# First projection of the second block: four of its 24 weight tiles taken earlier, the beta and alpha logits after them

### What does this kernel compute?

```python
# end of the first block
ff = silu(gate) * up @ w_down
h = h + rms_norm(ff, ln_post_ffn)

# start of the second block; x is h without the meta tokens
h = _rmsnorm(x, norm1)            # x * rsqrt(mean(x*x) + eps) * norm1
proj = h @ w_in                   # a_q, a_k, a_v (24 tiles of 128 channels), a_beta, a_alpha, ...
qkv = causal_conv_silu([a_q, a_k, a_v], conv_a)
beta = sigmoid(a_beta)
log_alpha = -exp(a_log) * softplus(a_alpha + dt_bias)
```

### What does the change do?

TensorE takes the first two of the 24 tiles beside `add_normed`, depth by depth, from the state times the norm's gain without its root (ScalarE makes its upper part before the square, VectorE its lower part in `add_normed`); VectorE multiplies these two tiles by the root after their evacuation. The next two tiles are taken depth by depth beside `normalise`, the fourth into a bank of its own; the lower parts of their weights are made inside `normalise`. The beta and alpha logits come behind the four tiles, the other 20 tiles after those. In the loops of ScalarE and VectorE the first two turns have no weight work, and `beside` keeps its code and place.

```diff
@@ -443,6 +443,7 @@
         T_BANKS, X_BANKS, TURN_BANKS = (0, 1, 6), (2, 3, 7), (4, 5)
         KK_BANKS, KQ_BANKS = (4, 7), (5, 6)
+        FOURTH_BANK = 3
         outb, squares = (w_hi_f[:, i, :, :].rearrange("p a b -> p (a b)") for i in range(2))
         hdot = sb("hdot", [P, UV])
@@ -778,7 +779,22 @@
                     last.then_inc(chunk_done, 1)
             last_sums(squares2)
-            sum_squares(squares2)
+
+            def two_tiles(out_banks, with_squares):
+
+                both = [take(), take()]
+                for k in range(DT):
+                    if with_squares:
+                        sum_tile(y1[:, :, META:L], k)
+                    count["norm"] += 1
+                    pe.wait_ge(norm_ready, count["norm"])
+                    for b, w in zip(out_banks, both):
+                        last = three(ps[:, b, :], [p[:, k, :] for p in w],
+                                     [x[:, k, :] for x in (hi2, parts(7))], k == 0, k == DT - 1)
+                        if k == DT - 1:
+                            last.then_inc(chunk_done, 1)
+
+            two_tiles([banks(1), banks(1)], True)
             meet(pe, 6)
@@ -828,9 +844,9 @@
                 if n == 0:
                     beta_alpha()
-                if n == 4:
+                if n == 5:
                     turn_rows()
-                if n == 6:
+                if n == 7:
                     last_decays()
                 if n in (6, 10, 14, 18):
@@ -840,7 +856,10 @@
                         turn_group(lambda j: VT[:, j, t * P:(t + 1) * P], 3 + t, 0)
-            project(24, (hi2, parts(7)), SEQ, True, beside, 1)
+            two_tiles([banks(1), FOURTH_BANK], False)
+            count["evac"] += 1
+            beside(0)
+            project(20, (hi2, parts(7)), SEQ, False, lambda n: beside(n + 4), 1)
             through(7)
@@ -1492,14 +1511,20 @@
                     ahead()
             inverse_root(SEQ)
-            squares_of_h()
+            for k in range(DT):
+                count["h"] += 1
+                act.wait_ge(h_ready, count["h"])
+                fn(hi2[:, k, :], h_all[:, k, META:L], ACT.Copy, scale=param("norm1")[:, k:k + 1]).then_inc(xhi_ready, 1)
+                square(y1[:, k, META:L], h_all[:, k, META:L])
             meet(act, 6)
             act.dma_start(h_rest.ap(), h_all[:, :, META:L]).then_inc(h_moved, 16)
             inverse_root(SEQ, rstd2)
+            tile()
+            tile()
             for k in range(DT):
                 split(tokens(2)[:, k, :], hi2[:, k, :])
-            act.wait_ge(norm_ready, 4 * DT + FT)
+            act.wait_ge(norm_ready, 5 * DT + FT)
             act.dma_start(low_rest.ap(), tokens_low).then_inc(low_moved, 16)
             dst3 = [tokens(0), tokens(1), tokens(2)]
@@ -1587,12 +1612,13 @@
                     take_keys(0)
                 if n < 24:
-                    arrive()
-                    if n < 23:
-                        ahead()
                     if n >= 2:
+                        arrive()
+                        if n < 23:
+                            ahead()
                         act.wait_ge(conv_done, n - 1)
-                    fn(cx[:, n % 2, 3:3 + SEQ], ps[:, bank_of("a_q", n) // 2, :], ACT.Copy).then_inc(evac, 1)
+                    from_bank = FOURTH_BANK if n == 3 else bank_of("a_q", n) // 2
+                    fn(cx[:, n % 2, 3:3 + SEQ], ps[:, from_bank, :], ACT.Copy).then_inc(evac, 1)
                     if n == 23:
                         ahead()
@@ -1886,7 +1912,7 @@
                 return v.tensor_tensor(lo, full, hi.bitcast(F32), ALU.subtract)
-            def normalise(full, src, gain, width, hi, lo, rstd=rstd):
+            def normalise(full, src, gain, width, hi, lo, rstd=rstd, beside=None):
                 count["rstd"] += 1
@@ -1894,6 +1920,8 @@
                         v.scalar_tensor_tensor(full[:, k, :], src[:, k, :], gain[:, k:k + 1], rstd[:, 0:width],
                                                ALU.mult, ALU.mult).then_inc(full_ready, 1)
+                    if k == 1 and beside:
+                        beside()
                     if k >= 1:
                         lower(full[:, k - 1, :], hi[:, k - 1, :], lo[:, k - 1, :]).then_inc(norm_ready, 1)
@@ -2049,17 +2077,29 @@
             meet(dve, 5)
             sum_all_but_last(squares2)
-            add_normed(y1[:, :, META:L], param("ln_post_ffn"))
-            meet(dve, 6)
             def weight_low(n):
                                 ).then_inc(w_low_dve, 1)
+            def lower_state(k):
+
+                count["xhi"] += 1
+                dve.wait_ge(xhi_ready, count["xhi"])
+                v.scalar_tensor_tensor(parts(7)[:, k, :], hx[:, k, :], param("norm1")[:, k:k + 1],
+                                       hi2[:, k, :].bitcast(F32), ALU.mult, ALU.subtract).then_inc(norm_ready, 1)
+
+            def next_weights_low():
+
+                weight_low(CONV0 + 2)
+                weight_low(CONV0 + 3)
+
             weight_low(CONV0)
             weight_low(CONV0 + 1)
-            normalise(tokens(2), hx, param("norm1"), SEQ, hi2, parts(7), rstd2)
+            add_normed(y1[:, :, META:L], param("ln_post_ffn"), lower_state)
+            meet(dve, 6)
+            normalise(tokens(2), hx, param("norm1"), SEQ, hi2, parts(7), rstd2, next_weights_low)
             normr = region(B[3], 8, SEQ)
             DEC, LT, QD = blocks(4), blocks(5), tokens(0)
@@ -2106,9 +2146,11 @@
             link(v.memset(cx[:, :, 0:3], 0.0))
             for n in range(24):
-                if n + PAIR < 24:
+                if PAIR <= n < 24 - PAIR:
                     weight_low(CONV0 + n + PAIR)
                 dve.wait_ge(evac, TILE["a_q"] + n + 1)
+                if n < 2:
+                    link(v.tensor_tensor(cx[:, n, 3:3 + SEQ], cx[:, n, 3:3 + SEQ], rstd2, ALU.mult))
                 if n >= 2:
                     dve.wait_ge(silu_done, n - 1)
```

### What did one profiled run look like?

How to read it: one execution, slowest core, us unless ns; L and a number is a source line. 1 busy time by engine, 2 the same in 40 slices (tenths; PEclk the granted TensorE clock), 3 DMA queues, 4 the chain that set the end, 5 groups by cost and what they waited for, 6 DMA issues and landing times.

```text
span 2992.0 us, 31604 instructions
## 1 busy us (share of the span) xinstructions
PE 2639.0 (88%) x11146; PEld 1768.2 (59%) x11146; DVE 1711.3 (57%) x3234; ACT 1108.1 (37%) x2518; POOL 1033.3 (35%) x710
## 2 busy tenths in 40 slices
PE   7998999998999999999999999878777777777777
PEld 6776688885778888889788655433333333333322
DVE  2176444414785441469426677686666666666644
ACT  3255422223675353433634333333222322232222
POOL 3210344441000014445144434444443444434432
PEclk9999999999999999999999999999999999999999
DMA  4111233333320023321234899999999999999997
GB/s 149 51 36 50 71 98 98 92 105 119 140 79 1 1 70 93 99 64 43 88 96 129 346 391 410 419 422 422 421 421 421 421 422 420 413 421 421 412 421 322
DMA packets 118970, 682.02 MB, mean 228 GB/s; under 512 B 16360, under 2 KB 17832, under 8 KB 52400
## 3 DMA queue, kind: packets, MB, share of 16 engines
q0 software_dynamic: 73728, 536.90, 43.3%
q1 hardware_dynamic: 32720, 116.93, 12.3%
q10 hardware_dynamic: 12384, 26.38, 2.5%
HBM read 671.71 MB, written 8.45 MB: 227 GB/s over the span
## 4 chain that ended last, share of the span: by engine, by line
PE 56%; DMA 25%; DVE 11%; ACT 4%; issue 3%; POOL 1%; ACTq 0%; DVEq 0%; PEldq 0%; PEld 0%; POOLq 0%
DMA arena<-in_experts,arena 25%; PE ps L517 12%; PE ps L518 12%; PE ps L519 12%; PE ps L1226 5%; PE ps L1204 5%; DVE arena L2483 3%; PE ps L900 1%; DVE arena L2288 1%; PE ps L939 1%; PE ps L671 1%; DVE arena L2270 1%; DVE arena L2287 1%; ACT coef L1854 1%; DVE h_all L2300 1%
## 5 line engine op out<-in xcount | busy, mean ns | idle before, releaser
L2507 POOL TENSOR_TENSOR ring_r<-ring,w_hi 128x1024 fp32r<-128x1024 f32 x179 | 443.6, 2479 | 1121.2 <-ACT w_hi L1250 1004.4
L1226 PE MATMUL ps<-arena 128*128 128x512 f32 x1384 | 657.3, 620 | 178.1 <-ACT arena L1858 178.0
L2546 POOL DMA_INDIRECT arena<-in_experts,arena x437 | 463.5, 1061 | 601.1 <-PE ps L1226 457.6
L2483 DVE SCALAR_TENSOR_TENSOR arena<-arena,ring 128x1024 f32<-128x1024 f32 x346 | 421.2, 1225 | 312.4 <-DMA arena<-in_experts,arena 311.6
L1226 PEld LDWEIGHTS ps<-arena 128*128 128x128 f32 x1384 | 261.3, 196 | 562.2 <-ACT arena L1858 283.7
L517 PE MATMUL ps<-hi_r,w_hi 128*128 128x512 f32 x1120 | 453.1, 405 | 18.6 <-DVE low_r L2018 6.8
L519 PE MATMUL ps<-hi_r,ring_r 128*128 128x512 f32 x1088 | 426.4, 392 | 0.0
L518 PE MATMUL ps<-slot_r,w_hi 128*128 128x512 f32 x896 | 349.9, 391 | 0.0
L1848 ACT ACTIVATE hgel<-hdot 128x2 f32<-128x2 f32 (+1 forms) x257 | 52.2, 203 | 799.2 <-DVE arena L2483 772.0
L1250 ACT ACTIVATE w_hi<-ring 128x1024 fp32r<-128x1024 f32 x171 | 180.7, 1057 | 450.7 <-PE ps L519 444.6
L517 PEld LDWEIGHTS ps<-hi_r,w_hi 128*128 128x128 f32 x1120 | 211.9, 189 | 77.1 <-issue 26.8
(11 more groups left out here) (384 smaller groups left out, 4276.5 us busy)
## 6 DMA issues: line engine op xcount, KB each, us to landing
ring<-in_weights SPq DMA_DIRECT2D x211, 512.0 KB, 3.6
arena<-in_experts,arena POOLq DMA_INDIRECT x437, 17.7
h_rest<-h_all ACTq DMA_DIRECT2D x2, 2048.0 KB, 8.3
arena<-decay_rows ACTq DMA_DIRECT2D x2, 2048.0 KB, 11.9
arena<-low_rest ACTq DMA_DIRECT2D x2, 2048.0 KB, 10.3
h_all<-in_xT ACTq DMA_DIRECT2D x2, 1056.0 KB, 6.6
h_all<-in_xT ACTq DMA_DIRECT2D x1, 2048.0 KB, 7.6
low_rest<-slot_r ACTq DMA_DIRECT2D x1, 2048.0 KB, 7.4
```

Source lines behind the costliest of these rows:

```text
L1226: last = mm(ps[:, yb + half, :], diag[:, at, :], rows_[:, D + half * 512:D + half * 512 + 512], start=e % PAIRS == 0, stop=e == TT * PAIRS ...
L2483: last = v.scalar_tensor_tensor(rows_[:, 0:D], rows_[:, 0:D], 1.0, h2tok[t], ALU.mult, ALU.mult, accum_out=hdot[:, at:at + 1])
L2507: g_.tensor_tensor(low, raw, w_hi[:, n % PAIR].bitcast(F32), ALU.subtract).then_inc(w_ready, 1)
L2546: g_.indirect_dma_start(rows, None, experts, bass.IndirectOffsetOnAxis(ap=idxu[:, t, col:col + 1], axis=0)).then_inc(landed, 16)
```

### How long did it take before?

| what | value |
|---|---|
| time, median of 3 runs (range) | 2994.85 us (2992.87 to 2995.32) |
| the profiled execution, its own time | 2993.77 us |
| its span | 2992.0 us |
| busy PE / PEld / DVE / ACT / POOL | 88% / 59% / 57% / 37% / 35% |
| chain that ended last, by engine | PE 56%, DMA 25%, DVE 11%, ACT 4%, issue 3%, POOL 1% |

### What was expected?

TensorE sets the pace until the feed-forward's last tile, then waits for VectorE. Logits ending near 759 us plus 13.5 us start the fifth tile near 772 us, some 10.5 us later: 3005 us, range 2999 to 3010 us.

### Did it help?

About level: a run takes 0.47% more time than it did.

| what | before | after |
|---|---|---|
| time, median (range) of 5 runs | 2994.85 us (2992.87 to 3000.64) | 3007.82 us (3005.72 to 3012.86) |
| the profiled execution, its own time | 2993.77 us | 3009.36 us |
| its span | 2992.0 us | 3007.6 us |
| busy PE / DVE / ACT | 88% / 57% / 37% | 88% / 57% / 37% |

The change makes the kernel 13.0 us slower: ratio 1.0047, 95% interval 1.0035 to 1.0058. The two profiled executions differ by 15.6 us.

What follows compares the result with a forecast made beforehand.

Steps and rivals of the forecast that it cites:

- The wait ahead of the fifth tile: Between logits and fifth tile: 19.0 us before, less ScalarE's 5.5 us wait, leaves 13.5 us with nothing for TensorE to do.
- The pair beside the residual: First two tiles, beside the residual: TensorE needs 2.27 us a depth, VectorE about 1.9 us; eight depths end near 732 us.
- the clock: Reduced clock after the idle gap: some 1.7 us beside the residual, again for the next pair; 20 later tiles as before.
- The sum: At the fifth tile: start near 772 us, some 10.5 us later than before, with 20 tiles following as before.
- The way to the other side: Behind the logits: fifth weight ready when they end, tile starts at 759 us, 2 us earlier than before, for 2993 us.

### Why was the prediction right, and where it was short?

The prediction said 3005 us with a range of 2999 to 3010 us; 3007.82 us was measured. The main cause of the loss is the one it named. With the beta and alpha logits behind four tiles, ScalarE and VectorE, which work in the order of their programs, wait for them in the first turn of their loops over the tiles (turn 0), and the evacuations, the betas and the weights that TensorE needs next come after. The kernel that prepares the fifth and sixth weight in turn 0, ahead of that wait, and has the betas' steps two turns later took 2993.26 us, 0.9996 of the time before (0.9987 to 1.0005), with everything else of the change in place.

- **The wait ahead of the fifth tile.** Forecast: 13.5 us, the 19.0 us from logits to weight in the kernel before, less ScalarE's 5.5 us wait for the second tile. Measured: 13.5 us, against 2.5 us before. With the logits one tile earlier the same 13.5 us lay between the logits and the fifth tile, 5.6 us of it filled by the fourth tile, 7.9 us idle, and the time was 3003.11 us. Three table loads of ScalarE at 1.28 us are in that chain. The Trainium skill, "ScalarE: Activation LUTs", section "What ACT_TABLE_LOAD costs", gives a load of about 1283 ns and a drain of about 1380 ns for each switch. The load agrees with the trace, the drain does not show: the load at 760.70 us starts 0.01 us after the activation ahead of it, and the next activation follows 0.02 us behind it, so the measurement decides, and a switch costs 1.3 us here.
- **The pair beside the residual.** Forecast: TensorE's 2.27 us a depth, above VectorE's 1.9 us, sets the pace. The trace bears this out (one float32 sum and six matmuls start every 2.25 us at full clock). So the pair does not fill a gap, it stands in front of the root: the root starts 12.1 us later in the change's trace (28.5 instead of 16.4 us after the feed-forward), and 10.9 to 11.0 us later in three traces of kernels with the same code up to there, close to the pair's 11.2 us of matmuls. TensorE's idle time up to the logits was 9.9 us of 29.5 us, and is 11.6 us of 48.2 us.
- **The step that was mis-sized is the clock.** The prediction gave 1.7 us of loss to each of the two pairs, and let the fifth tile and the 20 tiles behind it run as before. The fifth tile did not: its first 13 matmuls took 5.5 us instead of 3.0 us, because TensorE had stood idle for 13.5 us. With matmuls put into that wait the fifth tile ran at 0.23 us from the start. In the change's trace the pairs lost more than forecast too, some 2.9 us and 2.6 us. That part varied from execution to execution: in the kernel with the two weights prepared earlier, whose TensorE code is the same, it was 1.7 us and 2.1 us, and the logits started 46.3 instead of 48.2 us after the feed-forward. The third float32 sum of the first pair, 4.5 us behind the first at full clock, started 7.4 us behind it in the change's trace and 6.2 us in that kernel's.
- **The sum.** Forecast +10.5 us at the fifth tile; its own terms, 759 + 13.5 us less 761.3 us, give 11.2 us. Measured there +13.1 us: 11.0 us more wait, and logits that are done 2.1 us later, 1.9 us of which are the longer stretches at half clock just named. The clock's 2.5 us in the fifth tile bring the trace to 15.6 us at the fourth sum of heads. The medians differ by 13.0 us only: the profiled execution of the change was 1.5 us above its median, that of the kernel before 1.1 us below its own. So the total came 2.5 us over the forecast: the sum left out the fifth tile's clock and lost 0.7 us in rounding, and how large the clock's terms were in the other four executions no trace shows.
- **The way to the other side** (the weight ready when the logits end, so that the change would be 2 us faster) is what the kernel with both the earlier weights and the later betas built: its fifth tile starts 2.3 us earlier than before, right behind the logits. The gain does not last: a 1.4 us wait for the seventh weight follows, and the time is the one before within its interval.

With only the fifth and sixth weight moved ahead of the logits, 3001.19 us were measured where 2995 to 2998 us were expected, for the same cause: evacuations and the seventh weight were held back at the same place, and TensorE waited 7.8 us for them in four pieces.

What stays open: each half of the change alone, beside the kernel before, was not tried. Nor were the earlier weights and later betas tried on the kernel before; its trace has a wait of 2.5 us at that place, so a gain of about that size may be hidden in the 2993.26 us. That the pair beside the residual brings nothing is read from the traces (three more tiles ahead of the logits, 16.7 us of matmuls, start the logits 16.8 us later in the kernels with the shorter stretch at half clock).

### What carries over to other kernels?

When work of the busiest engine is moved ahead of a result that other engines wait for in their program's order, move those engines' waits as well: list what stands behind the wait (here three evacuations, three table loads and the next weights) and what the first engine still has to do meanwhile. Before putting work into a gap, compare it step by step with the engine that made the gap: here 2.27 us against 1.9 us a depth turned a gap into a delay of the root. An idle wait of TensorE can cost more than its length: here 13.5 us of it cost about 2.5 us more in the matmuls behind it.

### What did the runs show of the hardware?

After the 13.5 us in which TensorE did nothing, matmuls of 128 x 512 started every 0.43 us for 5.5 us and then every 0.23 us; with 54 matmuls in that wait they came at 0.23 us from the start, at a granted clock of 1.00 over 772 to 790 us. The granted clock was 0.50 in a stretch behind a 6.6 us wait too. The two levels are 1.2 and 2.4 GHz; the Trainium skill, "TensorE: Matmul & The Clock Gate", section "What's actually happening", has an idle array at half rate. The traces with the idle and with the filled wait agree with that. Not every wait had this price: behind one of 3.4 us, in the kernel with only the two weights earlier, matmuls started every 0.43 us for 5 us, and behind those of 2.1 and 1.4 us in the same trace every 0.23 us.

How long half clock lasted was not fixed by the code. Behind the same 5.0 us wait ahead of the two tiles beside the residual it held for about 6 us in two traces (the change and the one with the filled wait) and for about 3.5 us in the three others, whose TensorE code is the same up to there.

Less expected was a stretch without an idle wait: in the kernel with the filled wait the clock was 0.72 over 800 to 806 us. Sixteen matmuls of 8 x 4 that took 1.9 us stood before it, then five matmuls at full rate, then seven at 0.43 us (some 1.6 us lost). In the change and its other variants those sixteen left at most one slow matmul behind them. One trace of each kernel does not tell what set it off.
